# A float32 mixture-of-experts layer: the rows of w_down dealt over the partitions, and the moving operand of the gate and up products read at a step of four columns

**Profile.** How to read it: one execution, slowest core, us unless ns; L and a number is a source line. 1 busy time by engine, 2 the same in 40 slices (tenths; PEclk the granted TensorE clock), 3 DMA queues, 4 the chain that set the end, 5 groups by cost and what they waited for, 6 DMA issues and landing times.

```text
span 1282.0 us, 14965 instructions
## 1 busy us (share of the span) xinstructions
PE 1150.5 (90%) x5248; PEld 908.2 (71%) x5249; DVE 839.3 (65%) x786; ACT 665.0 (52%) x799; POOL 377.8 (29%) x455
## 2 busy tenths in 40 slices
PE   5999999999999989991389999999999999999940
PEld 4888888645655678871268888888888888888830
DVE  5322156656456732337549899889998889988826
ACT  5222212144356622213137778878778787777820
POOL 4047069913035720016102222222122121222110
PEclk9999999965589879995589999999999999999985
DMA  8211110200000030024069999999999999999729
GB/s 276 74 50 50 50 41 1 101 31 1 0 1 1 1 143 39 33 83 163 21 258 359 375 378 392 393 388 406 388 397 397 379 389 378 371 380 365 319 75 392
DMA packets 66571, 267.37 MB, mean 209 GB/s; under 512 B 15072, under 2 KB 15712, under 8 KB 49632
## 3 DMA queue, kind: packets, MB, share of 16 engines
q1 hardware_dynamic: 55584, 245.82, 49.9%
q0 software_dynamic: 9792, 16.80, 3.5%
q10 hardware_dynamic: 1152, 4.19, 0.8%
HBM read 259.96 MB, written 25.69 MB: 223 GB/s over the span
## 4 chain that ended last, share of the span: by engine, by line
PE 84%; DVE 8%; POOL 4%; DMA 2%; ACT 1%; issue 1%; POOLq 0%; SPq 0%; DVEq 0%; ACTq 0%
PE ps L1398 12%; PE ps L1400 12%; PE ps L1399 12%; PE ps L1521 10%; PE ps L1299 8%; PE ps L1373 7%; PE ps L1526 5%; PE ps L1309 5%; PE ps L1310 5%; PE ps L1311 4%; PE ps L1393 3%; POOL rp L521 1%; POOL inv L483 1%; PE ps L1456 1%; PE ps L1375 1%
## 5 line engine op out<-in xcount | busy, mean ns | idle before, releaser
L661 ACT ACTIVATE ew_hi<-ew_raw 128x2048 fp32r<-128x2048 f32 x198 | 374.6, 1915 | 71.9 <-DMA ew_raw<-in_expert_w_up 47.4
L1220 DVE TENSOR_TENSOR ew_lo<-ew_raw,ew_hi 128x2048 fp32r<-128x2048 f32 x128 | 287.5, 2288 | 30.2 <-ACT ew_hi L661 29.4
L1398 PE MATMUL ps<-ew_hi,xT_hi 128*128 128x512 f32 x528 | 211.1, 400 | 7.2 <-DVE ew_lo L1220 4.8
L1400 PE MATMUL ps<-ew_hi,xT_lo 128*128 128x512 f32 x528 | 207.7, 393 | 0.0
L1399 PE MATMUL ps<-ew_lo,xT_hi 128*128 128x512 f32 x528 | 207.4, 393 | 0.0
L1227 DVE TENSOR_TENSOR ew_lo<-ew_raw,ew_hi 128x2048 fp32r<-128x2048 f32 x65 | 147.8, 2291 | 23.6 <-ACT ew_hi L661 23.4
L1309 PE MATMUL ps<-w_hi,hn_lo 128*128 128x512 f32 x320 | 125.6, 393 | 1.2 <-DVE w_lo L937 1.2
L600 POOL COPY idx<-slots 128x1 int32 (+1 forms) x33 | 39.7, 1204 | 291.4 <-ACT y L661 291.4
L1311 PE MATMUL ps<-w_hi,hn_hi 128*128 128x512 f32 x320 | 125.0, 391 | 0.0
L1310 PE MATMUL ps<-w_lo,hn_hi 128*128 128x512 f32 x320 | 125.0, 391 | 0.0
L1398 PEld LDWEIGHTS ps<-ew_hi,xT_hi 128*128 128x128 f32 x528 | 100.3, 190 | 27.9 <-issue 5.0
(11 more groups left out here) (235 smaller groups left out, 1946.7 us busy)
## 6 DMA issues: line engine op xcount, KB each, us to landing
ew_raw<-in_expert_w_gate SPq DMA_DIRECT2D x66, 1024.0 KB, 7.9
ew_raw<-in_expert_w_up SPq DMA_DIRECT2D x66, 1024.0 KB, 8.7
ew_raw<-in_expert_w_down SPq DMA_DIRECT2D x66, 1024.0 KB, 7.3
w_raw<-in_w_in SPq DMA_DIRECT2D x40, 256.0 KB, 2.7
yin<-expert_rows SPq DMA_DIRECT2D x8, 1024.0 KB, 12.1
xin<-in_x SPq DMA_DIRECT2D x8, 512.0 KB, 8.4
wo_raw<-in_w_out SPq DMA_DIRECT2D x1, 4096.0 KB, 12.8
h<-in_x SPq DMA_DIRECT2D x8, 512.0 KB, 7.5
```

The source lines that it names most:

```text
L661: return nc.scalar.activation(dst, src, ACT.Copy)
L1220: dve.tensor_tensor(ew_lo[:, c, :], ew_raw[:, c, :], ew_hi[:, c, :].bitcast(F32), ALU.subtract)\
L1398: pe.matmul(dst, hi, w_hi, start=first, stop=False)
L1400: return pe.matmul(dst, lo, w_hi, start=False, stop=last)
```

**Old kernel.**

| | before |
|---|---|
| median of three runs (lowest to highest) | 1277.67 us (1275.14 to 1282.22) |
| the profiled execution's own time | 1283.69 us |
| its span | 1282.0 us |
| TensorE busy | 1150.5 us, 90% of the span |
| VectorE busy | 839.3 us, 65% |
| ScalarE busy | 665.0 us, 52% |
| GpSimd busy | 377.8 us, 29% |
| share of TensorE in the chain that ended last | 84% |
| gate and up matmuls (reading ew_hi and ew_lo, lines 1398 to 1400) | 528 on each line, 1,584 in all |
| median landing of a 1,024 KB chunk: gate, up, down | 7.9, 8.7, 7.3 us |

**Task.**

```python
def hier_moe(h, wg, bg, we, be, w_gate, w_up, w_down):
    ...
    flat_id = (grp * EXPERTS_PER_GROUP + top_e).reshape(-1)
    order = jnp.argsort(flat_id)
    tok = order // TOP_K_IN_GROUP
    xs = xt[tok]
    sizes = jnp.bincount(flat_id, length=N_EXPERTS).astype(jnp.int32)
    hg = lax.ragged_dot(xs, w_gate, sizes)      # w_gate, w_up: (32, 1024, 512)
    hu = lax.ragged_dot(xs, w_up, sizes)
    ys = lax.ragged_dot(jax.nn.silu(hg) * hu, w_down, sizes)   # w_down: (32, 512, 1024)
    ...
```

**Patch.** The chunks of w_down are cut as those of gate and up: partition p now holds rows 4p to 4p + 3, a run of 8 KB for each chunk. Row kk of partition p is then row 4p + kk of w_down, so the hidden values must be turned with the same numbering. For this the gate and up matmuls read the 512 columns of their moving operand (`ew_hi`, `ew_lo`) in the order 0, 4, 8, ..., 508, then 1, 5, ..., which is a step of 16 bytes in SBUF, and write them one after the other to PSUM.

```diff
         def expert_chunk(e, c):
 
             w = (expert_w_gate, expert_w_up, expert_w_down)[c // 2]
-            rows = w.shape[2] // 2
-            if c < GU:
-                dealt = w[0, bass.ds(e, 1), :, :].rearrange("o (p k) n -> p (o k) n", p=P)
-                return dealt[:, (c % 2) * (KD // 2):(c % 2 + 1) * (KD // 2), :]
-            return w[0, bass.ds(e, 1), (c % 2) * rows:(c % 2 + 1) * rows, :].rearrange("o (k p) n -> p (o k) n", p=P)
+            rows = w.shape[2] // P // 2
+            dealt = w[0, bass.ds(e, 1), :, :].rearrange("o (p k) n -> p (o k) n", p=P)
+            return dealt[:, (c % 2) * rows:(c % 2 + 1) * rows, :]
...
+            def dealt_columns(w):
+
+                return w.rearrange("p (q k) -> p k q", k=F // P)
+
             def side(i, which):
 
                 for kk in range(KD):
                     c, row = 2 * which + kk // (KD // 2), kk % (KD // 2)
                     if row == 0:
                         pe.wait_ge(gu_lo_done, GU * i + c + 1)
-                    ins = product(bank(which), xT_hi[:, kk, :], xT_lo[:, kk, :], by_row(ew_hi, c)[:, row, :],
-                                  by_row(ew_lo, c)[:, row, :], kk == 0, kk == KD - 1)
+                    ins = product(bank(which).rearrange("p (k q) -> p k q", k=F // P), xT_hi[:, kk, :], xT_lo[:, kk, :],
+                                  dealt_columns(by_row(ew_hi, c)[:, row, :]), dealt_columns(by_row(ew_lo, c)[:, row, :]),
+                                  kk == 0, kk == KD - 1)
                     if row == KD // 2 - 1:
                         ins.then_inc(gu_used, 1)
```

**After the run.** Slower: a run takes 28.7% more time than it did.

| | before | after |
|---|---|---|
| median (lowest to highest) | 1276.64 us (1275.14 to 1282.22), 4 runs | 1644.9 us (1639.02 to 1648.88), 4 runs |
| ratio after to before, 95% interval | | 1.2871 (1.281 to 1.2932) |
| span of the profiled execution, from its first to its last instruction | 1282.0 us | 1637.2 us |
| TensorE busy | 1150.5 us, 90% | 1505.7 us, 92% |
| first gate matmul to last down matmul's end | 636.00 to 1241.65: 605.7 us | 626.47 to 1596.57: 970.1 us |

The kernel became slower by 368 us, and at 1644.9 us it lies 10 us above the forecast range. In the profiled executions the stage of the experts took 970.1 - 605.7 = 364.4 us more.

What follows compares the result with a forecast made beforehand. The prediction took TensorE to bound the expert stage. It summed 1278 + 350 for stepped matmuls - 8 for load slack = 1620 us, and forecast 1610 us, range 1264 to 1635 us.

Steps and rivals of the forecast that it cites:

- TensorE sets the pace and nothing hides the added time: Expert stage: TensorE busy 200.00 of 200 us at full clock; VectorE and ScalarE already run beside it and hide none.
- a stepped read halves its rate: Gate and up matmuls: TensorE falls to half its rate, another 0.22 us for each of 1,584 matmuls, or 350 us.
- 8 us come back at the end: End of the expert stage: the loads get slack, which gives back some 8 us.
- cheaper loads of w_down could count where the stage fills and drains: Fill and drain of the expert stage, TensorE busy 33.70 of the last 82 us: longer w_down runs save 3 to 8 us.
- The reason given for the halving: Gate and up matmuls: each steps 16 bytes for every column, so four reads that were neighbours are far apart.
- a step of 16 bytes might be free: Rival, gate and up matmuls: TensorE reads the step as fast as contiguous columns, leaving only cheaper loads, 1272 us.
- The VectorE row as a guide: VectorE's far-step write of 1,024 elements, 2065 ns against 1284 contiguous, 1.6 times; on the gate and up matmuls, 1487 us.

**Why the prediction was right about the main cost and too low in its sum.**

**Main cause.** The gate and up matmuls read their moving operand at a step of four float32 columns, and each of them then took 0.4625 us instead of 0.229 from start to start. TensorE set the pace before (200.00 of 200 us busy in the full stretch), so this went straight to the time: 48 matmuls made the tile 28.93 us instead of 17.73, and 33 tiles times 11.20 is 370 us, where the medians moved by 368. With the step alone and the loads of w_down as before the kernel took 1648.95 us; with the loads alone it took 1278.13 us, 1.002 times the time before (1.0002 to 1.0039). With a flat step of four and no nesting it took 1647.91 us, with nested runs of 128 columns and no step 1272.84 us, each in one run.

**What failed.** Two terms of the prediction's sum: the stepped matmuls were to cost 350 us and cost 369, and 8 us were to come back from the loads and none did. Its range ended at 1635 us; measured were 1644.9.

**That TensorE sets the pace and nothing hides the added time: right.** After the change it is still busy for 200.00 of 200 us at a granted clock of 1.00, while VectorE's busy time there fell from 179.60 to 110.32 us, as fewer tiles fall into the stretch.

**That a stepped read halves its rate: right, but mis-sized.** The prediction put the cost at another 0.22 us for each of 1,584 matmuls, 350 us. It was 11.19 / 48 = 0.233 us, and 1,584 times that is 369 us. This is the larger part of what put the time 10 us above the top of the range. The halving was a guess that no row gave. It rested on TensorE taking a column in a fifth of VectorE's time per element, and that holds only against VectorE's stepped write (0.45 of 2.02 ns); against its contiguous one it is over a third (0.45 of 1.25). That the guess came so near is in good part luck.

**That 8 us come back at the end: wrong.** The prediction took 8 us off because the loads would have slack once TensorE is slower. The one long wait for w_down stands at the end of the stage, and both chains of work show it alike. Before the change (start and length in us):

```profile
1223.72 0.92 PE ps L1526 x4
...
1224.66 4.85 DMA ew_raw<-in_expert_w_down
...
1229.54 1.92 ACT ew_hi L661
...
1231.48 2.30 DVE ew_lo L1227
```

and after it:

```profile
1579.07 0.92 PE ps L1529 x4
...
1580.00 5.07 DMA ew_raw<-in_expert_w_down
...
1585.09 1.92 ACT ew_hi L659
...
1587.03 2.30 DVE ew_lo L1225
```

This is the first of the last tile's two chunks of w_down. The kernel issues its load only when the last matmul that reads the same chunk of the tile before has run, which in both kernels is after four of that tile's eight last matmuls. The load then took 4.85 us to land before the change and 5.07 after it, although the DMA share in the full stretch had fallen from 0.99 to 0.72. What starts this wait is that order and not the queue, so nothing came back. The matmuls read the split copies (`ew_hi`, `ew_lo`) and not the place that the load writes, so the load might start earlier; no run tried that.

With 350 put right to 369 and the 8 us struck out, the prediction's own sum is 1278 + 369 = 1647 us, against 1644.9 measured; the forecast of 1610 was moreover set 10 us under its sum of 1620, for which it gave no reason.

**What keeps it under that sum.** From the first gate matmul on, the profiles differ by 364.4 us, not 369.6. The starts that bound the first two tiles, before the change:

```profile
636.00 0.79 PE L1398 MATMUL ps<-ew_hi,xT_hi 128*128 128x512 f32 x1 [2.44 <-DVE xT_lo L1232]
...
649.31 1.04 PE L1299 MATMUL ps<-ident,xg 128*128 128x128 f32 x8
...
669.30 1.03 PE L1299 MATMUL ps<-ident,xg 128*128 128x128 f32 x8
```

and after it:

```profile
626.47 0.81 PE L1396 MATMUL ps<-ew_hi,xT_hi 128*128 128x512 f32 x1 [2.44 <-DVE xT_lo L1230]
...
648.77 1.06 PE L1297 MATMUL ps<-ident,xg 128*128 128x128 f32 x8
...
677.42 1.05 PE L1297 MATMUL ps<-ident,xg 128*128 128x128 f32 x8
```

Line 1299, after the change 1297, turns the rows of the next tile. In the first tile the gate and up matmuls took 13.31 us before and 22.30 after, only 8.99 more; the second tile took 19.99 and 28.65, only 8.66 more. The 31 tiles behind them took 11.20 more each. TensorE began both tiles after a wait, at a granted clock of 0.50, which costs contiguous reads much time and stepped ones next to none (last section). That is 2.2 and 2.5 of the 5.2 us. The rest lies behind the last wait: the last tile's down matmuls, contiguous in both kernels, took 0.6 us less after the change, as the clock rose after 2.7 us there and after 4.0 before, and the wait took 0.2 us more.

**That cheaper loads of w_down could count where the stage fills and drains: wrong.** The prediction put up to 8 us on this. With the loads alone changed, to runs of 8 KB instead of 4 KB, and the numbering made good where the hidden values are turned, the whole stage of the experts took 605.6 us against 605.7, its first and last tiles included, and the time stayed at a ratio of 1.002. The DMA share of the weights' queue was 90.1% for the same 142 MB in both. The Trainium skill, "DMA: Bandwidth & Descriptors", section Specifications, asks for transfers of at least 512 bytes for the full rate; both sizes lie far above it, and this agrees with the two equal shares.

**The reason given for the halving: too narrow.** The prediction said that four neighbouring reads were now far apart, and weighed against it that a step of 16 bytes might be free. But a smaller step costs the same. If what counted were how many reads share 16 bytes, a step of two columns would have been free, and so would pairs of neighbours. With a step of two a matmul took 0.45 us (1628.24 us in all), and with pairs, 32 bytes from one to the next, a tile took 28.9 us (1640.5 us). The Trainium skill, "SBUF — State Buffer", under "Door 1: The DMA port swizzle", says that two hits of a 16-byte line absorb the latency and that four float32 can be stepped over for free. For TensorE's moving operand in float32r neither holds here, and the measurement decides: a step of 8 bytes cost 0.45 us where contiguous columns cost 0.229, and one of 16 bytes 0.4625.

**The VectorE row as a guide: of little use.** VectorE takes 1.6 times as long for a write at a far step as for a contiguous one (2065 against 1284 ns for 1,024 elements). That ratio would have given 1487 us; TensorE's was 0.4625 / 0.229 = 2.0. What TensorE pays for a stepped read cannot be taken from what another engine pays for a stepped write.

**What to carry to other kernels.**

Keep the moving operand of float32r matmuls contiguous in its innermost level: a step of two or four columns, or pairs of columns, doubled the matmul, while runs of 128 columns, read out of their order, were free. If a numbering has to be changed, change it where little is read, as in the four weight loads of the turning of the hidden values (from 139 to 209 ns each, and nothing for the tile), not in the 48 matmuls that set the pace. Before longer DMA runs are bought, look whether a load is late at all, and whether it waits for bandwidth or for the matmuls after which the kernel issues it.

**What the hardware showed that was not expected.**

**The stepped read hardly depends on TensorE's clock.** As the first tile begins, after waits of 7.61 and 2.44 us, the granted clock is at half. The timeline of after in that stretch, with the time to the next start as the cost:

```profile
628.47 0.64 PE L1397 MATMUL ps<-ew_lo,xT_hi 128*128 128x512 f32 x1
628.93 0.64 PE L1398 MATMUL ps<-ew_hi,xT_lo 128*128 128x512 f32 x1
629.39 0.64 PE L1396 MATMUL ps<-ew_hi,xT_hi 128*128 128x512 f32 x1
...
631.70 0.65 PE L1398 MATMUL ps<-ew_hi,xT_lo 128*128 128x512 f32 x1
632.16 0.65 PE L1396 MATMUL ps<-ew_hi,xT_hi 128*128 128x512 f32 x1
```

and its windows, with the granted clock as the third number from the end:

```profile
628.47:628.90 0.43, 0.43 (x2) 0.31 (x1) 0.43 (x1) 0.00 (x0) 0.00 (x0) 0.50 0.14 57
626.50:630.00 3.50, 3.50 (x8) 2.48 (x9) 2.29 (x1) 1.67 (x2) 0.00 (x0) 0.53 0.25 62
...
632.00:634.00 2.00, 2.00 (x5) 0.83 (x4) 0.00 (x0) 0.00 (x0) 0.00 (x0) 1.00 0.31 57
```

The mean of the first 3.5 us is 0.53, as the clock rises at their end. Contiguous matmuls at half the clock, in the first tile before the change, with their window:

```profile
638.72 0.63 PE L1398 MATMUL ps<-ew_hi,xT_hi 128*128 128x512 f32 x1
...
640.00 0.63 PE L1398 MATMUL ps<-ew_hi,xT_hi 128*128 128x512 f32 x1
```

```profile
638.72:640.00 1.28, 1.28 (x4) 0.99 (x3) 0.02 (x1) 0.00 (x0) 0.00 (x0) 0.50 0.00 0
```

A stepped matmul costs 0.46 us at 0.50 and at 1.00 alike, that is 512 / 0.46, some 1.1 columns a nanosecond. A contiguous one costs 0.43 us at 0.50 (1.2 GHz; 638.72 to 640.00 for three) and 0.227 at 1.00 (2.4 GHz). So at the lower level of the clock the step costs only 0.03 us a matmul, and nearly all of its price shows at the higher one. Something that TensorE's clock does not set limits the stepped read, since an operand that merely went twice through the array would have cost twice as much at half the clock. What sets its rate was not found.

**Pairs are as dear as single columns.** Between runs of two columns (0.46 us a matmul) and of 128 (0.229) nothing was measured, so the shortest run that reads at full rate stays open.
